# Three overflow weight buffers and a later first overflow block in a mixture-of-experts stage

## The diff under test

The o weights get a third buffer (a second `wov` tensor of 12 KB a partition). Room for it is made by one buffer in place of two for the tails' rows (`xh`), four in place of five for the overflow rows (`xo`), and one 64-row tensor for both 32-row outputs (`yh`). `held` is gone: every m load is issued right after the block that frees its buffer. The formula for `seq` now gives m0 m1 m2 m3 o0 o1 m4 o2 m5 and so on. Three overflow weight loads are issued at the start instead of two, and one more tensor is cleared by GpSimd.

```diff
-                NW, NXO, NXT = 3, 5, 5
+                NW, NXO, NXT, NWO = 3, 4, 5, 3
...
-                wo1 = sb(st_, "wov", [128, 6144], BF16)
-                wo = [wo1[:, :], arena[:, 3, :]]
-                woB = [[Buf("wov")], slotB(3)]
+                wo1 = [sb(st_, "wov%d" % i, [128, 6144], BF16) for i in range(2)]
+                wo = [wo1[0][:, :], arena[:, 3, :], wo1[1][:, :]]
+                woB = [[Buf("wov0")], slotB(3), [Buf("wov1")]]
...
-                for i in range(2):
+                for i in range(NWO):
                     tr.op("pool", lambda e: e.memset(wo[i], 0.0), writes=woB[i])
...
-                    xh = [sb(s2, "xh%d" % i, [128, D], BF16) for i in range(2)]
-                    xhB = [Buf("xh%d" % i) for i in range(2)]
+                    xh = [sb(s2, "xh", [128, D], BF16)]
+                    xhB = [Buf("xh")]
...
-                    yh = [sb(s2, "yh%d" % i, [T2, D], F32) for i in range(2)]
+                    yh_ = sb(s2, "yh", [2 * T2, D], F32)
+                    yh = [yh_[T2 * i:T2 * i + T2, :] for i in range(2)]
...
                     def load_wo(j):
-                        p = j % 2
+                        p = j % NWO
...
-                        want = -(-(e - 1) * J // (NE - 2)) if e > 1 else 0
+                        want = -(-(e - 2) * J // (NE - 3)) if e > 2 else 0
...
                             if i + NW < NE:
-                                if (i + NW) in STAGED[l]:
-                                    load_w(l, i + NW)
-                                else:
-                                    held.append(i + NW)
+                                load_w(l, i + NW)
...
-                            if i + 2 < J:
-                                load_wo(i + 2)
-                            while held:
-                                load_w(l, held.pop(0))
+                            if i + NWO < J:
+                                load_wo(i + NWO)
...
-                    for j in range(2):
+                    for j in range(NWO):
                         load_xo(j)
                         load_wo(j)
-                    for j in range(2, NXO):
+                    for j in range(NWO, NXO):
                         load_xo(j)
-                    held = []
-                    last_ov = max(j for j in range(J) if j % 2)
+                    last_ov = max(j for j in range(J) if j % NWO == 1)
...
-                        if k == 2 or seq[k] == ("m", NE - 1):
-                            while held:
-                                load_w(l, held.pop(0))
```

More of the change, by code:

```diff
@@ L831, in load_x @@
                         if e % 4 == 0:
-                            g, q = e // 4, (e // 4) % 2
+                            g, q = e // 4, 0
                             tr.dma("sp", "xh%d" % q, [(xh[q][:].bitcast(U16), xs[4096 + g * 128:4096 + (g + 1) * 128, :], xsB, [xhB[q]])])
@@ L860, in of @@
                             return i, CAP, w[i % NW], wB[i % NW], xT[i % NXT], xTB[i % NXT]
-                        return i, 128, wo[i % 2], woB[i % 2], xU[i % 3], xUB[i % 3]
+                        return i, 128, wo[i % NWO], woB[i % NWO], xU[i % 3], xUB[i % 3]
                     def turn(src, sB):
@@ L888, in XT @@
                             g = i // 4
-                            b, pv = turn(xh[g % 2], xhB[g % 2])
+                            b, pv = turn(xh[0], xhB[0])
                             for r in range(4):
@@ L932, in DN @@
                             tr.op("dve", lambda e: e.tensor_copy(out=ym[p][:], in_=y2(4, 128)), reads=[PB[4], PB[5]], writes=[ymB[p]])
-                            tr.op("act", lambda e: e.activation(out=yh[p][:], in_=y2(6, T2), func=AF.Copy),
+                            tr.op("act", lambda e: e.activation(out=yh[p], in_=y2(6, T2), func=AF.Copy),
                                   reads=[PB[6], PB[7]], writes=[yhB[p]])
                             tr.dma("sp", "ym%d" % p, [(ys[i * 128:(i + 1) * 128, :], ym[p][:].bitcast(I32), [ymB[p]], [ynew()])])
-                            tr.dma("sp", "yh%d" % p, [(ys[4096 + i * T2:4096 + (i + 1) * T2, :], yh[p][:].bitcast(I32), [yhB[p]],
+                            tr.dma("sp", "yh%d" % p, [(ys[4096 + i * T2:4096 + (i + 1) * T2, :], yh[p].bitcast(I32), [yhB[p]],
                                                        [ynew()])])
                             if i + NW < NE:
-                                if (i + NW) in STAGED[l]:
-                                    load_w(l, i + NW)
-                                else:
-                                    held.append(i + NW)
+                                load_w(l, i + NW)
                         else:
```

## What the kernel has to compute

```python
def hierarchical_moe(xn, rg_w, rg_b, re_w, re_b, w_gate, w_up, w_down):
    t = xn.reshape(-1, D)                       # D = 1024, 32 experts, F = 256
    g_idx = argmax(t @ rg_w + rg_b)             # one group of four
    e_sel = (t @ re_w + re_b)[group g_idx]      # its eight experts
    top_v, top_i = lax.top_k(e_sel, 2)          # two experts per token
    ...
    for e in range(32):
        hdn = silu(t @ w_gate[e]) * (t @ w_up[e])
        out = out + (hdn * combine[:, e:e + 1]) @ w_down[e]
```

## Baseline

| | before |
|---|---|
| median of 3 runs | 1888.91 us (1885.78 to 1893.54) |
| profiled execution | 1888.96 us |
| span of its slowest core (core 0) | 1887.9 us |
| spans of the eight cores | 1857.4 to 1887.9 us |
| PE, DVE, ACT, POOL busy | 73%, 42%, 43%, 29% of the span |
| HBM traffic | 574.05 MB read, 171.44 MB written |
| the chain of work that ended last | PE 44%, DMA 30%, DVE 8%, issue 8%, ACT 7% |

### Its profile

How to read it: one execution, slowest core, us unless ns; L and a number is a source line. 1 busy time by engine, 2 the same in 40 slices (tenths; PEclk the granted TensorE clock), 3 DMA queues, 4 the chain that set the end, 5 groups by cost and what they waited for, 6 DMA issues and landing times.

```text
span 1887.9 us, 34378 instructions; the slowest of 8 cores (1857.4 to 1887.9 us)
## 1 busy us (share of the span) xinstructions
PE 1374.8 (73%) x11371; PEld 969.8 (51%) x11467; DVE 784.3 (42%) x2116; ACT 806.6 (43%) x1592; POOL 556.0 (29%) x596
## 2 busy tenths in 40 slices
PE   3899299953487586773589888889853688788744
PEld 2787277732366465652335444454332566666533
DVE  2667177763122132221334555555452223232267
ACT  2454155431133233332476667566631234343354
POOL 4001111215132232322544333423214333232270
PEclk8999699976788798886788889889875899898965
DMA  9999987953989789687999545753683698889687
GB/s 166 263 222 113 129 116 110 161 112 110 201 208 218 192 212 238 151 216 176 168 144 152 114 86 105 137 90 73 91 156 123 167 263 213 273 225 278 181 282 253
DMA packets 104966, 325.18 MB, mean 172 GB/s; under 512 B 35009, under 2 KB 45633, under 8 KB 95960
## 3 DMA queue, kind: packets, MB, share of 16 engines
q0 software_dynamic: 63968, 191.22, 57.1%
q1 hardware_dynamic: 40824, 131.75, 20.1%
HBM read 574.05 MB, written 171.44 MB: 395 GB/s over the span
## 4 chain that ended last, share of the span: by engine, by line
PE 44%; DMA 30%; DVE 8%; issue 8%; ACT 7%; POOL 2%; DVEq 0%; ACTq 0%; another core or an unknown queue 0%; POOLq 0%; SPq 0%
PE psb L906 10%; DMA sb_wov<-wcat,sb_o_rw 8%; DMA sb_arena<-wcat 7%; PE psb L445 6%; DMA xs<-sb_xr,sb_slot 5%; PE psb L925 5%; DMA sb_arena<-wcat,sb_o_rw 4%; PE psb L1203 4%; PE psb L1260 3%; PE psb L614 3%; DMA sb_arena<-w_in 2%; PE psb L496 2%; PE psb L868 2%; PE psb L1298 2%; PE psb L1263 2%
## 5 line engine op out<-in xcount | busy, mean ns | idle before, releaser
L913 DVE TENSOR_TENSOR sb_hd<-psb,sb_sil 128x256 bf16<-128x256 f32 (+1 forms) x128 | 58.6, 458 | 515.3 <-PE psb L906 481.6
L906 PE MATMUL psb<-sb_xT,sb_arena 128*128 128x160 bf16 x2048 | 185.9, 260 | 77.3 <-DMA sb_arena<-wcat 76.1
L906 PEld LDWEIGHTS psb<-sb_xT,sb_arena 128*128 128x128 bf16 x2048 | 172.7, 110 | 103.9 <-issue 103.0
L445 PE MATMUL psb<-sb_xnA,sb_arena 128*128 128x256 bf16 (+1 forms) x1728 | 199.7, 275 | 16.2 <-DMA sb_arena<-w_in 11.7
L445 PEld LDWEIGHTS psb<-sb_xnA,sb_arena 128*128 128x128 bf16 x1728 | 166.6, 102 | 40.5 <-issue 21.4
L925 PE MATMUL psb<-sb_arena,sb_hd 128*32 128x512 bf16 (+1 forms) x600 | 157.3, 390 | 2.5 <-issue 0.8
L162 POOL DMA_INDIRECT xs<-sb_xr,sb_slot x66 | 68.3, 1035 | 263.2 <-DVE sb_cv L464 108.5
L933 ACT ACTIVATE sb_yh<-psb 32x1024 f32<-32x1024 f32 x64 | 64.8, 1013 | 182.6 <-PE psb L925 182.6
L911 ACT ACTIVATE sb_sil<-psb 128x256 f32<-128x256 f32 (+1 forms) x128 | 52.8, 412 | 209.2 <-PE psb L906 208.5
L875 ACT ACTIVATE sb_xT<-psb 128x1024 bf16<-128x1024 bf16 (+1 forms) x96 | 76.1, 810 | 127.7 <-PE psb L868 76.0
L1287 DVE TENSOR_TENSOR sb_OT<-psb,sb_rden 64x256 bf16<-64x256 f32 x128 | 53.3, 417 | 172.4 <-ACT sb_rden L1284 99.6
(11 more groups left out here) (187 smaller groups left out, 2750.8 us busy)
## 6 DMA issues: line engine op xcount, KB each, us to landing
wst<-wcat POOLq DMA_DIRECT2D x76, 768.0 KB, 18.8
sb_arena<-wst SPq DMA_DIRECT2D x38, 1536.0 KB, 15.4
sb_arena<-wcat POOLq DMA_DIRECT2D x26, 1536.0 KB, 15.1
ys<-sb_ym SPq DMA_DIRECT2D x64, 512.0 KB, 10.5
sb_xg<-xs SPq DMA_DIRECT2D x64, 256.0 KB, 8.2
xs<-sb_zrow POOLq DMA_DIRECT2D x1, 10240.0 KB, 95.7
sb_h<-xT POOLq DMA_DIRECT2D x8, 1024.0 KB, 63.7
ys<-sb_yh SPq DMA_DIRECT2D x64, 128.0 KB, 9.9
```

The lines of the kernel that those rows point to most:

```text
L445: tr.op("pe", lambda e: e.matmul(ph(bank, half, n), lhsT=wcol(j, c, part), rhs=xn[p2][:, c, :n], start=(c == 0), stop=(c == NCH - 1)), rea ...
L906: tr.op("pe", lambda e: e.matmul(ps[:, bank * 512 + f * n:bank * 512 + (f + 1) * n], lhsT=w_[:, col:col + 128], rhs=x_[:, c, 0:n], start=( ...
```

## Timing with the edit

The edit saved 2.7% of the run time.

The changed kernel takes 1838.01 us (median, 1834.82 to 1841.35) against 1888.38 us before: a ratio of 0.973, with a 95% interval of 0.9702 to 0.9759. That is 50.4 us less.

A forecast was written before the change was run, and what follows sets the result against it. The prediction took DMA transfers as the bound on the expert blocks, 333 and 265 us on core 0. Gains of 29 + 17 = 46 us, with costs at nothing, gave 1843 us, range 1815 to 1874 us.

The forecast's parts named there:

- The bytes stay, the gaps close: Expert blocks of both layers: no work is removed; deeper prefetch only partly fills idle DMA stretches, so less than 161 us.
- the floor: Expert blocks, core 0: DMA transfers of 333 and 265 us; without idling the stages could shrink by 59 and 51 us.
- half of layer 0's room and a third of layer 1's: Expert blocks: the part of the 59 and 51 us counted as gained, 29 + 17 = 46 us.
- a higher granted clock: TensorE: less idling lifts the clock from 0.86 a little, worth nothing separate since it lands on the DMA floor.
- dropping the hold: Expert blocks: without it the f32 expert loads go out one block earlier; no separate size given.
- The fourth expert's wait is paid back: Layer 0: its load queues behind three overflow loads, but overflow weights already landed make up for the wait.
- The costs named as free: One more GpSimd clearing of 5.22 us fits into 7.11 us idle; trimmed row buffers still load several blocks ahead.
- The case against the change: Expert blocks: DMA saturated in effect, early f32 loads delay overflow loads, fourth expert stalls; about 1900 us; slower given 0.05.

## Looking back

### Why the prediction was right

**The main cause is the third buffer for overflow weights.** The kernel before with this buffer alone, and the row buffers trimmed to make room for it, took 1849.8 us, a ratio of 0.978 (0.971 to 0.985), so about 42 of the 50 us. The changed kernel without it, all else kept, took 1915.1 us against 1838.0 us with it: 77 us apart. With two buffers an overflow load is issued when the overflow block two before it is through, and TensorE waited 70 us for such weights in layer 0 on core 0; with three it waited 19 us. Step by step: 1888.4 us before, 1849.8 us with the third buffer, 1835.9 us with the hold dropped too (the hold kept an expert's f32 load back until the next overflow load was out), 1838.0 us with the new order of blocks as well.

**"The bytes stay, the gaps close" held.** The forecast took the DMA engines' busy time as the floor: 333 and 265 us of transfers in windows of 392 and 316 us on core 0. HBM traffic did not change by a digit, and the DMA share in the blocks rose from 0.82 and 0.81 to 0.90 and 0.90 (means of the cores). In the variant with three buffers, no hold and the old order, the share was 0.99 in a window of 340 us of layer 0 on core 0: there the floor is all but reached. The floor itself is good to a few per cent: that variant needed 329 us for the stretch whose floor was put at 333 us, and in layer 1 the transfers took 281 us after the change against 270 us before. The Trainium skill says in "Perfetto Trace Analysis", under "Identifying the Most-Contended Engine", that the occupancy of the 16 DMA engines misleads and HBM utilization should be looked at instead. Here the busy share was good enough: share x time gave 333 us before and 326 us after for layer 0 on core 0, while the rate rose from 205 to 224 GB/s. The same page says under "Optimization Strategy" that a bubble that keeps repeating can mean too few buffers for the next tile; the experiments agree.

**Both gains in the blocks were under-sized, and the sum came out by a loss that was not forecast.** The prediction took half of layer 0's room and a third of layer 1's, 29 + 17 = 46 us, and gave no row for either share. On core 0 the blocks got shorter by 46.5 us (421.9 to 375.4) and 23.5 us (338.4 to 314.9), 70 us in all. Of this 14.2 us were given back on core 0 between the two layers' blocks (582.2 to 596.4 us), 11.2 us in the mean of the cores, and 3.2 us behind layer 1's blocks. So that 1843 us forecast lies so near to 1838.0 us measured is partly luck: two errors cancel. The forecast also put a higher granted clock at nothing. In layer 0 on core 0, from 480 us on, the 45 us are about 25 us less waiting for weights (107.9 to 82.9 us) and 15 us less busy time for the same matmuls (275.9 to 260.8 us, granted clock 0.86 and 0.88). Whether the clock saved time by itself or only filled time in which TensorE would have waited is not shown.

**Most of the 11 us between the layers is a wait that moved, as far as the traces tell.** In both kernels the last part of the attention's query weights (`sb_arena<-wq`, 1,536 KB) is loaded on GpSimd's queue right behind the store of the last overflow block but one. Behind it comes the store of the last overflow block, and the combine can gather only when that has landed. In the kernel before, TensorE still waited 6.1 to 8.7 us on every core for the last overflow block's weights, and the query load used that time. On core 0, first TensorE's timeline, then GpSimd's (start, busy us, what, idle time before it):

```profile
861.66 3.57 PE L906 MATMUL psb<-sb_xU,sb_wov 128*128 128x128 bf16 x32 [7.06 <-DMA sb_wov<-wcat,sb_o_rw]
```

```profile
857.52 0.62 POOL L145 DMA_DIRECT2D sb_arena<-wq  x1
872.08 0.99 POOL L162 DMA_INDIRECT ys<-sb_yo,sb_o_rx  x1 [13.93 <-ACT sb_yo L944]
875.02 1.03 POOL L162 DMA_INDIRECT sb_y<-ys,sb_slot  x1 [1.95 <-DMA ys<-sb_yo,sb_o_rx]
```

In the changed kernel these weights are there in time. The query load goes out only 6.9 us ahead of the last store, and the gather follows the store by 8.9 instead of 2.9 us:

```profile
820.53 0.60 POOL L145 DMA_DIRECT2D sb_arena<-wq  x1
827.39 0.99 POOL L162 DMA_INDIRECT ys<-sb_yo,sb_o_rx  x1 [6.26 <-ACT sb_yo L942]
836.32 1.03 POOL L162 DMA_INDIRECT sb_y<-ys,sb_slot  x1 [7.94 <-DMA ys<-sb_yo,sb_o_rx]
```

In the mean of the cores the time from the start of the last down matmul to the combine's first matmul rose from 14.7 to 23.2 us, 8.5 of the 11.2 us; from there to the first attention scores it is 61.9 us in both. The stretch between the layers is 591 to 596 us in every variant, also in those with two buffers, and all of them have the trimmed row buffers. The trims are not what makes this part of it: with two buffers, no hold, the old order and the trims, one core of the eight still waited 6.2 us for the last overflow block's weights, and its gather came 2.9 us behind the store, as in the kernel before (on the other seven that wait is at most 1.1 us; core 0 has none and waits 7.0 us ahead of the overflow block before it). That core:

```profile
837.12 0.61 POOL L145 DMA_DIRECT2D sb_arena<-wq  x1
850.76 1.00 POOL L162 DMA_INDIRECT ys<-sb_yo,sb_o_rx  x1 [13.02 <-ACT sb_yo L942]
853.70 1.03 POOL L162 DMA_INDIRECT sb_y<-ys,sb_slot  x1 [1.95 <-DMA ys<-sb_yo,sb_o_rx]
```

Over the 64 cores of the eight traces, the nine on which the query load went out 10 us or more ahead of the last down matmul have their first gather 5.2 to 7.4 us behind the start of that matmul, and the other 55 have it 9.6 to 19.6 us behind. No kernel with this load moved was run, so the cause is read from traces and not tested, and the other 2.7 us stay open.

**What dropping the hold is worth depends on the number of buffers.** The prediction counted it as helping. With three buffers it does: 1849.8 us with the hold, 1835.9 us without (order of before in both, same chip). With two it does not: 1911.0 us, the row buffers trimmed too, against 1891.8 us of the kernel before. Of these 19 us about 7 us lie in the expert blocks and 9 us in the stretch between them, where the moved wait of the last paragraph is. The waits say why nothing was gained. Both kinds of load go through GpSimd's one queue. With two overflow buffers TensorE waits for overflow weights, and an expert load put ahead of them takes from one wait to give to the other (in layer 0 on core 0 waits for overflow weights rose from 70.1 to 101.6 us, those for f32 expert weights fell from 37.8 to 1.5 us). With three, it waits for the experts' own f32 weights, and holding them back is what hurts (62.7 us with the hold, 45.3 us without). The Trainium skill states in "DMA: Bandwidth & Descriptors", section "Issuing engines are not separate DMA queues", that transfers run on the same 16 DMA engines whichever engine started them. The trace agrees: from 530 to 823 us of the changed kernel GpSimd's queue took 50.3% and SyncE's queue 45.0% of the 16 engines, together nearly all there is.

**"The fourth expert's wait is paid back" was too kind.** The new order puts the fourth expert ahead of the first overflow block, and in layer 0 its load stands behind three overflow loads: a wait of 34.4 us on core 0, the longest of the eight. With the old order layer 0's blocks took 348.3 us instead of 358.4 us in the mean of the cores, one execution of each; with the load one place earlier, 354.3 us. So about 10 us of that wait were not paid back on the mean core. On the metric, which is the slowest core, it is not separated: 1835.9 us with the old order, 1832.4 us with the earlier load, 1838.0 us as changed, with overlapping intervals. No gain from the new order is seen anywhere.

**The costs named as free were free.** The extra clearing of 5.22 us ends at 460.3 us, before the index columns, and GpSimd still idles 2.91 us for them. The trimmed row buffers bring TensorE no new wait in layer 0 on core 0: 15.0 us for the tails' rows in both kernels, and 7.1 us before and none after for the overflow rows.

**The case against the change did not come.** It said that the DMA engines are saturated in effect, that the early expert loads only push the overflow loads back, and that the time is about 1900 us. Such kernels exist, but only without the third buffer, at 1911 and 1915 us.

### What to carry to other kernels

In this kernel TensorE waited for loads whose buffer came free two blocks ahead, and the DMA engines were busy for only 0.8 to 0.85 of that stretch; a third buffer turned the gaps into transfers. Busy share times length gave the floor, and the gain here was about 80% of the room down to it in layer 0 (46.5 of 59 us) and about half in layer 1 (23.5 of 51 us). On a queue that runs in order, ask before each reordering which load arrives last: dropping the same hold was worth 14 us with three buffers and nothing with two. After such a change look at who ends the longest wait now, and at both ends of the stage: at its first block, where the deeper prefetch stands in its own way, and at its last store, which may now stand behind a load for the next stage that used to hide in a wait.

### What was not expected of the hardware

A load takes longer while the stage gets faster. On the pages, the median from issue to landing of the f32 expert loads went from 15.1 to 20.3 us. The kernel before:

```profile
sb_arena<-wcat POOLq DMA_DIRECT2D x26, 1536.0 KB, 15.1
```

The changed kernel:

```profile
sb_arena<-wcat POOLq DMA_DIRECT2D x26, 1536.0 KB, 20.3
```

The time of one load is no measure of the rate when loads queue up. The granted clock of TensorE in the blocks rose with the filled gaps, from 0.864 to 0.884 of full speed in layer 0 and from 0.897 to 0.919 in layer 1 (means of the cores). It is a mean over stretches at 1.2 and at 2.4 GHz, and the first 32 gate and up matmuls after the wait of 34.4 us took 3.74 us where the same 32 take 2.39 us in a stretch without such a wait.
